# First loads on two DMA queues, x in halves: a hybrid decoder layer on eight cores

### What does this kernel compute?

```python
def hybrid_mixer(xn, mem_n, w_in, ...):
    proj = xn @ w_in                                   # 1024 -> 1792
    q_a, k_a, v_a, c_h, c_b, c_c, q_m = jnp.split(proj, SPLIT_POINTS, axis=-1)
    ...                                                # QK-norm
    attn_out = sliding_window_attention(q_a, k_a, v_a, attn_sinks)
    conv_out = short_gated_conv(c_h, c_b, c_c, conv_w, conv_b)
    mem_out = memory_cross_attention(q_m, mem_n, w_mem_kv, mem_q_norm, mem_k_norm)
    merged = jnp.concatenate([rms_norm(attn_out, out_norm_attn),
                              rms_norm(conv_out, out_norm_conv),
                              rms_norm(mem_out, out_norm_mem)], axis=-1)
    return merged @ w_out

def reference(x, mem, ...):
    x = x + hybrid_mixer(rms_norm(x, norm_mix), rms_norm(mem, norm_mem), ...)
    return x + (jax.nn.silu(xn @ w_gate) * (xn @ w_up)) @ w_down   # xn = rms_norm(x, norm_ffn)
```

### Which lines change?

x is loaded in halves of 256 KB, each with a semaphore of its own, on SyncE's queue, with the identity, the columns and the memory rows between and behind them. The halves of pieces 0 and 1 and the whole of piece 2 are issued by ScalarE ahead of its table load. The first run of filling matmuls goes from 11 to 9. The half x1b is turned after three projections and no longer before the first; the orders of turning, splitting and projecting follow on TensorE, ScalarE and VectorE.

```diff
--- before.py
+++ after.py
@@ -34,7 +34,7 @@
 BY_SEVEN = PAIRS - 2
 HALF_BANK = 256
 BANK = 512
-WARM_UP = 11, 12
+WARM_UP = 9, 12
 EPS = 1e-6
 MASKED = -1e30
 ACT_SET = "natural_log_exp_and_others"
@@ -270,7 +270,7 @@
         s = Parts()
         s.half_in = [[sem(f"piece{i}_half{b}_in") for b in range(2)] for i in range(CHUNKED)]
         s.raw_in = [sem(f"raw{r}_in") for r in range(RAW_SLOTS)]
-        s.x_in = [sem(f"x{i}_in") for i in range(SLOTS)]
+        s.x_in = [[sem(f"x{i}{b}_in") for b in "ab"] for i in range(SLOTS)]
         s.mem_in = [sem(f"mem{i}_in") for i in range(MT)]
         s.cols_in, s.ident_in, s.mask_in = sem("cols_in"), sem("ident_in"), sem("mask_in")
         s.high_ready, s.low_ready, s.piece_used = sem("high_ready"), sem("low_ready"), sem("piece_used")
@@ -293,7 +293,7 @@
         ROOTS = ["x", "k", "q", "xm", "km", "conv", "attn0", "attn1", "mem0", "mem1", "y"]
         SQUARES = ["x", "k", "q", "xm", "km", "y"]
 
-        TURNED = ["x1a", "x1b", "x2a", "x0a", "x2b", "x0b", "m0a", "m0b", "m1a", "m1b"]
+        TURNED = ["x1a", "x2a", "x0a", "x1b", "x2b", "x0b", "m0a", "m0b", "m1a", "m1b"]
 
         SPLIT_Y = ["y0a", "y1a", "y0b", "y1b"]
         MIX = ["conv", "attn0", "attn1", "mem0", "mem1"]
@@ -377,28 +377,23 @@
                             sp.wait_ge(s.w_summed, [down_piece(p) for p in range(BY_SEVEN)].index(i - RAW_SLOTS) + 1)
                     sp.dma_start(m.raw[:, i % RAW_SLOTS, :], d["pieces"][i]).then_inc(s.raw_in[i % RAW_SLOTS], 16)
 
-                def load_x(slot):
-                    to = m.halo[:, :] if slot == 0 else m.y[:, slot - 1, :]
-                    sp.dma_start(to, d["x"][slot]).then_inc(s.x_in[slot], 16)
-
-                def load_half(i, b):
-                    part = slice(b * 2 * CHUNK, (b + 1) * 2 * CHUNK)
-                    sp.dma_start(m.raw[:, i, part], d["pieces"][i][:, part]).then_inc(s.half_in[i][b], 16)
+                def load_x(slot, b):
+                    part = slice(b * D // 2, (b + 1) * D // 2)
+                    to = m.halo[:, part] if slot == 0 else m.y[:, slot - 1, part]
+                    sp.dma_start(to, d["x"][slot][:, part]).then_inc(s.x_in[slot][b], 16)
 
                 def load_mem(i):
                     sp.dma_start(m.mem[:, i, :], d["mem"][i]).then_inc(s.mem_in[i], 16)
 
+                load_x(1, 0)
                 sp.dma_start(m.ident[:, :], d["ident"]).then_inc(s.ident_in, 16)
-                load_x(1)
                 sp.dma_start(m.cols[:, :], d["cols"]).then_inc(s.cols_in, 16)
-                load_half(0, 0)
-                load_half(0, 1)
-                load_x(2)
-                load_x(0)
-                load_half(1, 0)
-                load_half(1, 1)
+                load_x(2, 0)
+                load_x(0, 0)
+                load_x(1, 1)
+                load_x(2, 1)
+                load_x(0, 1)
                 load_mem(0)
-                load(2)
                 load_mem(1)
                 load(3)
                 load(4)
@@ -428,7 +423,7 @@
 
                 def turn_x(slot, b):
                     rows = m.halo[:, :] if slot == 0 else m.y[:, slot - 1, :]
-                    pe.wait_ge(s.x_in[slot], 16)
+                    pe.wait_ge(s.x_in[slot][b], 16)
                     use = U[f"x{slot}{'ab'[b]}"]
                     use.wait_free(pe)
                     turn(use, 4 * b, rows)
@@ -756,29 +751,29 @@
                 warm_up(WARM_UP[0])
                 pe.wait_ge(s.ident_in, 16)
                 turn_x(1, 0)
-                turn_x(1, 1)
                 warm_up(WARM_UP[1])
                 project_a(0, 1, 0)
+                turn_x(2, 0)
                 project_a(0, 1, 1)
-                turn_x(2, 0)
+                turn_x(0, 0)
                 project_a(0, 1, 2)
+                turn_x(1, 1)
+                project_a(0, 2, 0)
+                project_a(0, 2, 1)
                 project_a(0, 1, 3)
-                turn_x(0, 0)
-                project_a(0, 2, 0)
                 turn_x(2, 1)
-                project_a(0, 2, 1)
                 project_a(0, 2, 2)
                 project_a(0, 2, 3)
-                turn_x(0, 1)
                 project_a(0, 0, 0)
                 project_a(0, 0, 1)
+                turn_x(0, 1)
                 project_a(0, 0, 2)
                 project_a(0, 0, 3)
                 project_a(1, 1, 0)
                 project_a(1, 1, 1)
                 project_a(1, 1, 2)
+                turn_mem(0)
                 project_a(1, 1, 3)
-                turn_mem(0)
                 project_a(1, 2, 0)
                 project_a(1, 2, 1)
                 project_a(1, 2, 2)
@@ -878,6 +873,10 @@
             def _(act):
                 steps = Steps(act, s.act_steps)
 
+                def load_half(i, b):
+                    part = slice(b * 2 * CHUNK, (b + 1) * 2 * CHUNK)
+                    act.dma_start(m.raw[:, i, part], d["pieces"][i][:, part]).then_inc(s.half_in[i][b], 16)
+
                 def high(i):
 
                     act.wait_ge(s.raw_in[i % RAW_SLOTS], raw_count(i))
@@ -904,7 +903,8 @@
                                           accum_out=total)
 
                 def square_x(slot):
-                    act.wait_ge(s.x_in[slot], 16)
+                    for b in range(2):
+                        act.wait_ge(s.x_in[slot][b], 16)
                     rows = m.halo[:, :] if slot == 0 else m.y[:, slot - 1, :]
                     return square_rows(rows, m.ss["x"][:, slot:slot + 1])
 
@@ -1066,19 +1066,24 @@
                         wait_used(act, down_piece(p - 1))
                     act.activation(m.wsh[:, :, :], m.ws[:, :, :], ACT.Copy).then_inc(s.wsh_ready, 1)
 
+                load_half(0, 0)
+                load_half(0, 1)
+                load_half(1, 0)
+                load_half(1, 1)
+                act.dma_start(m.raw[:, 2, :], d["pieces"][2]).then_inc(s.raw_in[2], 16)
                 act.preload_act_table_set(ACT_SET)
                 high_turned(m.xh, "x1a", own(1))
-                high_turned(m.xh, "x1b", own(1))
                 act.wait_ge(s.cols_in, 16)
                 high_chunk(0, 0)
                 high_chunk(0, 1)
                 high_chunk(0, 2)
+                high_turned(m.xh, "x2a", own(2))
                 high_chunk(0, 3)
-                high_turned(m.xh, "x2a", own(2))
                 high_turned(m.xh, "x0a", own(0))
+                high_chunk(1, 0)
+                high_turned(m.xh, "x1b", own(1))
+                high_chunk(1, 1)
                 high_turned(m.xh, "x2b", own(2))
-                high_chunk(1, 0)
-                high_chunk(1, 1)
                 high_chunk(1, 2)
                 high_chunk(1, 3)
                 high_turned(m.xh, "x0b", own(0))
@@ -1455,23 +1460,23 @@
 
                 dve.wait_ge(s.cols_in, 16)
                 gain_turned("x1a", G_MIX)
-                gain_turned("x1b", G_MIX)
                 low_turned(m.xl, m.xh, "x1a", own(1))
-                low_turned(m.xl, m.xh, "x1b", own(1))
                 low_chunk(0, 0)
                 low_chunk(0, 1)
+                gain_turned("x2a", G_MIX)
                 low_chunk(0, 2)
-                gain_turned("x2a", G_MIX)
-                low_chunk(0, 3)
                 low_turned(m.xl, m.xh, "x2a", own(2))
                 gain_turned("x0a", G_MIX)
+                low_chunk(0, 3)
+                low_turned(m.xl, m.xh, "x0a", own(0))
+                gain_turned("x1b", G_MIX)
+                low_chunk(1, 0)
+                low_turned(m.xl, m.xh, "x1b", own(1))
                 gain_turned("x2b", G_MIX)
-                low_turned(m.xl, m.xh, "x0a", own(0))
+                low_chunk(1, 1)
                 low_turned(m.xl, m.xh, "x2b", own(2))
-                low_chunk(1, 0)
+                low_chunk(1, 2)
                 gain_turned("x0b", G_MIX)
-                low_chunk(1, 1)
-                low_chunk(1, 2)
                 low_chunk(1, 3)
                 low_turned(m.xl, m.xh, "x0b", own(0))
                 gain_turned("m0a", G_MEM)
```

### What did one profiled run look like?

How to read it: one execution, slowest core, us unless ns; L and a number is a source line. 1 busy time by engine, 2 the same in 40 slices (tenths; PEclk the granted TensorE clock), 3 DMA queues, 4 the chain that set the end, 5 groups by cost and what they waited for, 6 DMA issues and landing times.

```text
span 305.9 us, 5294 instructions; the slowest of 8 cores (304.7 to 305.9 us)
## 1 busy us (share of the span) xinstructions
PE 299.9 (98%) x2100; PEld 272.8 (89%) x2100; DVE 235.0 (77%) x342; ACT 182.9 (60%) x278; POOL 29.3 (10%) x75
## 2 busy tenths in 40 slices
PE   7999999999999999999999999999999999999995
PEld 6988887899777788999999999999999999999984
DVE  0788864989888498759979696969698796967943
ACT  1479978896997968567373555544553637355300
POOL 0001052014312220360000000000000000000000
PEclk9999999999999999999999999999999999999999
DMA  6999993464006152653555646464546374560003
GB/s 176 304 312 340 339 340 126 147 227 177 2 2 214 62 184 93 208 206 137 200 213 186 227 152 258 142 201 171 193 154 246 137 253 161 181 232 2 0 2 137
DMA packets 8664, 53.91 MB, mean 176 GB/s; under 512 B 1088, under 2 KB 1216, under 8 KB 2880
## 3 DMA queue, kind: packets, MB, share of 16 engines
q1 hardware_dynamic: 8640, 53.57, 50.5%
HBM read 52.52 MB, written 1.05 MB: 175 GB/s over the span
## 4 chain that ended last, share of the span: by engine, by line
PE 95%; DMA 2%; DVE 1%; ACT 0%; issue 0%; SPq 0%
PE bank L159 27%; PE bank L160 27%; PE bank L161 27%; PE bank L426 2%; PE bank L568 2%; DMA x_then_y<-in_x 2%; PE bank L579 2%; PE bank L460 2%; PE bank L456 1%; PE bank L458 1%; PE bank L593 1%; PE bank L421 1%; PE bank L606 1%; PE bank L620 0%; DVE y_low L1383 0%; ACT y_high L1038 0%
## 5 line engine op out<-in xcount | busy, mean ns | idle before, releaser
L886 ACT ACTIVATE weights_high<-weights_raw 128x2048 fp32r<-128x2048 f32 x44 | 84.1, 1917 | 60.0 <-PE bank L161 59.9
L1211 DVE TENSOR_TENSOR weights_low<-weights_raw,weights_high 128x2048 fp32r<-128x2048 f32 x44 | 101.1, 2297 | 9.8 <-ACT weights_high L886 9.8
L159 PE MATMUL bank<-y_high,weights_high 128*128 128x256 f32 x352 | 99.2, 282 | 0.5 <-DVE y_low L1383 0.5
L161 PE MATMUL bank<-y_high,weights_low 128*128 128x256 f32 x352 | 98.9, 281 | 0.0
L160 PE MATMUL bank<-y_low,weights_high 128*128 128x256 f32 x352 | 98.9, 281 | 0.0
L159 PEld LDWEIGHTS bank<-y_high,weights_high 128*128 128x128 f32 x352 | 66.3, 188 | 1.1 <-issue 0.7
L160 PEld LDWEIGHTS bank<-y_low,weights_high 128*128 128x128 f32 x352 | 66.3, 188 | 0.4
L161 PEld LDWEIGHTS bank<-y_high,weights_low 128*128 128x128 f32 x352 | 66.3, 188 | 0.0
L159 PE MATMUL bank<-weights_high,hid_high 128*128 128x512 f32 (+1 forms) x70 | 25.6, 366 | 0.0
L160 PE MATMUL bank<-weights_low,hid_high 128*128 128x512 f32 (+1 forms) x70 | 25.6, 366 | 0.0
L161 PE MATMUL bank<-weights_high,hid_low 128*128 128x512 f32 (+1 forms) x70 | 25.5, 365 | 0.0
(11 more groups left out here) (251 smaller groups left out, 565.1 us busy)
## 6 DMA issues: line engine op xcount, KB each, us to landing
weights_raw<-in_pieces SPq DMA_DIRECT2D x44, 1024.0 KB, 5.8
weights_raw<-in_pieces SPq DMA_DIRECT2D x4, 512.0 KB, 10.1
mask<-in_masks SPq DMA_DIRECT2D x1, 1536.0 KB, 15.9
x_then_y<-in_x SPq DMA_DIRECT2D x2, 512.0 KB, 7.9
mem_rows<-in_mem SPq DMA_DIRECT2D x2, 512.0 KB, 16.1
out<-x_then_y SPq DMA_DIRECT2D x4, 256.0 KB, 2.3
halo_rows<-in_x SPq DMA_DIRECT2D x1, 512.0 KB, 10.7
ident<-in_ident SPq DMA_DIRECT2D x1, 64.0 KB, 1.9
```

Of the source, the lines that this page charges most:

```text
L159: pe.matmul(out, sh, mh, start=start, stop=False)
L161: return pe.matmul(out, sl, mh, start=False, stop=stop)
L886: act.activation(weights(m.wh, i), m.raw[:, i % RAW_SLOTS, :], ACT.Copy).then_inc(s.high_ready, 1)
L1211: dve.tensor_tensor(weights(m.wl, i), m.raw[:, i % RAW_SLOTS, :], weights(m.wh, i), ALU.subtract).then_inc(s.low_ready, 1)
```

### How long did it take before?

| | |
|---|---|
| time, median of 2 | 308.19 us |
| profiled execution, time | 307.9 us |
| its span (slowest core; all 304.7 to 305.9) | 305.9 us |
| TensorE busy | 299.9 us, 98% |
| VectorE, ScalarE, GpSimd busy | 235.0, 182.9, 29.3 us |
| bytes moved on the core | 53.91 MB, mean 176 GB/s |
| chain that ended last | TensorE 95%, DMA 2%, VectorE 1% |

### Did it help?

Run time went up by 2.4%.

| | before | after |
|---|---|---|
| time, median | 307.99 us (307.46 to 309.26, 10 runs) | 315.43 us (12 runs, 11 of them 314.10 to 316.81, one 351.81) |
| ratio | | 1.0239, interval 1.0216 to 1.0262 |
| profiled execution, its time | 307.9 us | 315.07 us |
| its span, slowest core | 305.9 us | 312.8 us |
| spans of the eight cores | 304.7 to 305.9 us | 309.4 to 312.8 us |

Slower by 2.4%, where the prediction had 305.9 us. In a few runs of any of these kernels the cores of one die or both ran at a lower clock and took 340 to 352 us; ratios and comparisons leave those out. These lines of the page after show that the same work was done. TensorE is busy for 300.5 us against 299.9, and its idle time went from 6.0 to 12.3 us, so 6.3 of the 6.9 us by which the span grew are waiting.

A forecast was written before the change was run, and what follows sets the result against it. Bound where the change acts: TensorE, itself held by the first x tile's arrival and its filling work. First projection 2.6 us earlier, minus 0.45 for x1b, plus 0.15 for the stall: 2.3 us saved, so 305.9 us, range 304.9 to 307.4.

The forecast's parts named there:

- a second queue should raise: First 8 us: a second queue should raise the 180 GB/s transfer rate; the first half of x lands at 5.3 us.
- The first projection runs at 9.9 us: Start of TensorE's work: first projection at 9.9 us after the change, 2.6 us earlier than the 12.5 taken for before.
- Four transposes and the second filling: TensorE ahead of the first projection: four transposes take 0.97 us, the second run of filling matmuls about 3.6 us.
- From the first projection on TensorE stays busy: After the first projection: TensorE busy 7.29 of 7.50 us, then 8.00 of 8.00; low-chunk stall of 0.2 to 0.4 us.
- A microsecond saved at the start reaches the end: Start to end: time saved early survives unless a transfer or another engine becomes the limit; 2.3 us expected to survive.
- the slack of 3 us on piece 2: ScalarE's split of piece 2 at 24.07 us: its data had landed about 3 us before, so later pieces keep up.
- the gain of 2.3 us: Whole change: 2.6 us from the earlier first projection, less 0.45 for turning x1b later, plus 0.15 for the low-chunk stall.
- Two small terms of the sum: Around the first projection: 0.15 us added for the low-chunk stall, and about 12.5 us as its time before the change.
- The way to a slower time: Start: x shares bandwidth with the piece, lands near 7 us; TensorE idles, matmuls stay slow, VectorE's order stalls them: 308.9 us.

### Why was the prediction wrong?

The main cause first. The kernel got slower, 315.43 against 307.99 us, because on the second queue the pieces of weights took turns with x, the identity and the columns, in a stretch where the DMA engines were nearly full already, and what TensorE and VectorE need first came late. With the five loads of pieces put back on SyncE's queue and all else of the change kept, the kernel took 308.56 us, so the second queue is worth 6.9 of the 7.4 us. With the same bytes on the same two queues, but the loads of pieces 0 and 1 in rows of 2048 bytes instead of 4096, it took 311.57 us (one of four runs 315.63); columns and halves of x then landed sooner, the identity hardly.

- **"a second queue should raise" the rate of the first 8 us, so that the first half of x lands at 5.3 us: wrong, and the step that failed.** The half landed at 5.8 to 8.1 us over the eight cores, at 8.1 on the slowest. The mean rate of the eight cores in the first 8 us was 169 GB/s, against 159 before, and to 12.5 us the bytes were the same, 2.69 and 2.67 MB; the second queue took its share from the first. Between 8 and 12 us ScalarE's queue moved 269 packets and 0.98 MB, SyncE's 241 packets and 0.15 MB on the slowest core. The Trainium skill's page "DMA: Bandwidth & Descriptors", section "Queues, rings and completion order", says that each DMA engine goes round its queues a packet at a time. The near equal counts agree with equal turns, 269 to 241 in this kernel and 486 to 484 with the smaller packets. The Trainium skill, same page, section "Rules for kernel authors", says that spreading loads over issuing engines brings no bandwidth, as the same 16 DMA engines serve them all; the rates agree with that too.

- **The first projection runs at 9.9 us: wrong by 4.7 us on the slowest core, where it ran at 14.58.** Four transposes and the second filling took 0.9 and 3.6 us there, as forecast (0.97 and 3.6); the whole error lies ahead of them. The forecast looked only at x, and put no time on the identity, now second in its queue. It landed 7.4 us after its issue on core 3 (1.9 before), the columns after 10.2 us (6.0 before). On the slowest core the transposes began at 10.06 and the first projection came 2.3 us later than before (12.28) instead of 2.6 earlier. Issuing identity and columns first does not help: x itself is then late, the first transposes begin at 11.32 us on core 0 and 13.67 on the slowest, and the time is 314.21 us.

- **From the first projection on TensorE stays busy, with a stall of a few tenths: wrong.** It waited 2.13 us for the halo's half and 0.55 for x1b, both on SyncE's queue behind the turns of 3 MB of pieces. With piece 0 alone on the second queue no core had these two waits, the late start remained, and the kernel took 311.75 us.

- **A microsecond saved at the start reaches the end: not borne out even on one queue.** With one queue and all else of the change, the slowest core's first projection came at 8.09 us, against 12.28 before, and the kernel still took 308.56 us, 0.6 more than the 307.95 of its comparison. ScalarE waited 3.96 us for the second half of piece 0, TensorE 2.77 and 1.08 us for the halo. The forecast had read the slack of 3 us on piece 2, at 24 us, and carried it to all transfers; the early ones had none. The trace before held a hint: core 0 had its first projection at 9.76 us, 2.5 us ahead of core 3, and its span was shorter by 0.9 us only (305.0 and 305.9), with a wait of 0.90 us for the next tile of x. So in this order of loads the gain of 2.3 us does not come; how much a better order would keep isn't known.

- **Two small terms of the sum were off.** The forecast added 0.15 us for a stall on the low chunks that it called about equal, with no row behind it, and took 12.5 us for the first projection before, where the timeline has 12.28. Both are small beside the 4.7 us.

- **The way to a slower time was named, with its size missed.** The text had x landing near 7 us, TensorE idle, its matmuls slow into the projections, and 308.9 us. The half of x did land near that, but on the slowest core the identity landed at about 10, the columns at 12.6, and the halo at 19, and none of the three was in its price.

- **What the halves of x and the new orders cost: little by themselves.** With everything on one queue they cost the 0.6 us above. The old kernel with whole x and old orders, its pieces alone moved to ScalarE's queue, took 312.72 us, 4.8 us of loss. The changed kernel lost 2.7 us more. That this is the half rows, whose packets are the weaker side of each turn, fits but was not isolated.

- **The clock.** In six of eight cores the granted clock fell to 0.5, that is 1.2 GHz, for 3.4 us, in two of them twice, between 7 and 24 us, each time behind a wait of TensorE; before, no core's did in that stretch. Cores 0 and 3 waited as long (2.62 and 3.42 us at the start) and kept 2.4 GHz. Filling the waits with more matmuls left a drop in two cores only and gave 315.71 us, no gain. Estimated from the cores of the changed kernel, with and without a drop behind the halo, it cost the slowest core about 1.3 of its 6.9 us (11.0 against 9.7 us for the same work); no run isolated it.

### What carries over to other kernels?

Where the 16 DMA engines are already nearly full, a second issuing queue brings hardly more bytes here (2.69 against 2.67 MB in 12.5 us); it decides who goes first, and gave the larger packets the larger share. Keep what the first instructions need (identity, gains, the first tile) and what competes with it on one queue in the order of need. Holding the bulk loads back until the small ones have landed is another way, which no run here tried. Before moving a load, look in the trace at the stretch's DMA share, and at the packet sizes of everything that would share it. And compare the cores of the trace you have: where one starts earlier and ends hardly earlier, as here, a gain at the start may not reach the end.

### What was not expected of the hardware?

- Two queues on nearly full DMA engines came out about one packet for one: 269 and 241, 486 and 484 packets in 4 us. A 27.5 KB load took 10.2 us to land.
- The turn was not always one row. The columns' rows of 220 bytes began about 170 ns apart, one of theirs and one of a piece's (16 and 159 ns); the identity's rows of 512 bytes mostly ran one right behind the other, 24 to 27 ns apart. And with smaller packets on the other queue the columns landed 2.3 us sooner, the identity 0.3.
- The size of the competitor's packets mattered as much as its amount: rows of 2048 bytes gave 311.57 us, a third of the bytes 311.75 us.
- Issuing the small loads first did not protect the start: the first half of x then landed so late that TensorE waited 8.48 us for it on one core.
